# PEER layer of a hybrid decoder step: 224 instead of 256 prompt tokens served by row fetches, the second tile's 96 tokens spread over 128 partitions

## Chip, cores, metric

One NeuronCore of one Trainium2 chip. The metric is the device time in microseconds of one launch.

## What is computed

One inference step of a one-layer decoder: 512 prompt tokens and 64 sample tokens (8 sequences of 8), D = 2048, all fp32. A modulated norm and a mixer (RG-LRU and gated DeltaNet heads) come first; then the PEER layer, which the change touches:

```python
def block_fn(xb):                                   # xb: tokens x 2048
    qry = (xb @ p['peer_wq']).reshape(PEER_BLOCK, PEER_HEADS, 2, PEER_HALF)
    s = jnp.einsum('phsd,hsnd->phsn', qry, p['peer_subkeys'])
    ...
    u_rows = p['peer_u'][idx]                       # idx: tokens x 8 x 16, of 16384 experts
    act = jax.nn.gelu(jnp.einsum('phkd,pd->phk', u_rows, xb))
    coef = (gates * act)
    return jnp.einsum('phk,phkd->pd', coef, p['peer_v'][idx])
```

idx are the top 16 of 128 x 128 pairs of keys, for each of 8 heads. peer_u and peer_v have 16384 rows of 2048 (134 MB each). Every token uses 128 rows of each. The outputs are the normed results of all tokens and the new states of the mixer.

## The kernel before

Activations lie transposed: 128 features on the partitions, 16 tiles of features, 576 tokens in the free dimension. Dense products are fp32-like, made of three fp32r products: each weight half (128 x 1024, 512 KB, a raw buffer) is rounded by ScalarE (whi, split_hi, L244), the remainder is made by GpSimd (wlo, split_lo, L248) or, for every fourth half, by VectorE (L253), and TensorE multiplies whi with the high part, whi with the low part and wlo with the high part of the activations. Four whi and four wlo slots stand between; in the PEER stage there are four raw buffers. SP loads the halves (load_half, L238); it waits for the low part of the half four back.

The PEER layer is computed in two ways. The first SPT = 256 prompt tokens (two tiles of 128 on the partitions) are served **by rows**: for tile and slot j (128 = 8 heads x 16), one indirect DMA by GpSimd (fetch, L1804) brings row idx[p, j] of peer_u or peer_v for each of 128 tokens, 128 x 8 KB, into a ring buffer. VectorE (take, L2159) multiplies it with the tile's tokens in PSUM (rows4) and sums (L2169, udot), later multiplies v rows with coef and adds into rows4 (L2182; the first of a tile L2180). That is 2 x 2 x 128 = 512 fetches and takes. The sum over a tile is left in a ring buffer, and from_rows (L2063) transposes both back at the end.

The other DT = 320 tokens are served **densely**: A(g) multiplies all experts' u of group g (512 experts, 32 groups, 8 halves of 24 matmuls) with the 320 tokens (gemm_dense, L263), ScalarE applies gelu (L2117), VectorE multiplies with a gate matrix that is zero where an expert was not chosen (L2191), ScalarE and VectorE split the result (chi L2120, clo L2196), and B(g) multiplies with v (L2095, 8 steps s of 24 matmuls) into two PSUM banks, which VectorE adds to outacc (L2224).

Order. The query stage (from L1548) makes the products with w_q for both sets of tokens (256 + 320 columns, L280), the key scores and top-16 (VectorE), turns the two row tiles over (to_rows) and does A(0) and A(1) early. The gate stage (from L1822) builds the gate matrix for the dense tokens: per eight tokens one one-hot product by VectorE (L1874) and eight by L1898, four-token matmuls (L1849), a copy by ScalarE, and a store to DRAM (gateD, 8 blocks of GB = 40 tokens). GpSimd issues the first RING0 = 4 fetches there. The PEER stage (from L1987) then runs turns of B(2i), A(2i+2), B(2i+1), A(2i+3), i = 0 to 14 (group_turn, L1946), and last_groups (B(30), B(31)). SP, TensorE and ScalarE run these as three loops (groups, L1956) of 4, 4 and 7 turns, with work of ScalarE between them (between_rows); GpSimd and VectorE have them unrolled.

Takes and fetches are placed by hand: one per step s in B, and in A as rows_due (L1978) tells, two per column step c in the first eight turns (the u rows, 32 a turn) and 144 spread over the 56 steps of the last seven (the v rows). next_row fetches up to RING = 6 rows ahead (four in the v half, LAG = 2), after the low half of the same step; in GpSimd's queue each fetch waits for the take that frees its ring buffer. B(31) waits for all takes, then comes from_rows.

Of the kernel before, what the change touches and what calls it, by code (L numbers as in the profile page):

```python
# [14 lines left out]
P = 128  # L15
D = 2048
# [33 lines left out]
PACK = 5 * CW + 4 * NB * PL + 2 * P + NB  # L50
ACT_STEPS_A_TURN = 27
# [10 lines left out]
def constants():  # L62

    c = np.zeros((P, CONSTS), np.float32)
# [9 lines left out]
    c[:, C_IOTA:C_IOTA + P] = np.arange(P)[None, :]  # L74
    return c
# [54 lines left out]
def build(nc, a):  # L130
    stack = ExitStack()
    with stack:
# [51 lines left out]
        gateD = nc.dram_tensor("gateD", [NGB, P, NKEY, GB], F32, kind="Internal").ap()  # L184

# [157 lines left out]
        with nc.Block() as block:  # L343
            @block.sync
            def _(sp):
                sp.dma_start(const[:, :], a["consts"]).then_inc(S.consts, 16)
# [1181 lines left out]
        with ExitStack() as c5:  # L1528
# [23 lines left out]
            with nc.Block() as block:  # L1552
# [31 lines left out]
                def _(pe):  # L1584
# [29 lines left out]
                    def to_rows(tile):  # L1614

                        for kt in range(KT):
                            o = rows4[:, kt * P:(kt + 1) * P]
                            pe.matmul(o, hi_s[:, kt, tile * P:(tile + 1) * P], identr[:, :], start=True, stop=False)
                            m = pe.matmul(o, lo_s[:, kt, tile * P:(tile + 1) * P], identr[:, :], start=False, stop=True)
                        m.then_inc((S.x0t, S.x1t)[tile], 1)  # L1620
# [15 lines left out]
                def _(act):  # L1636
# [38 lines left out]
                    act.copy(xrow[:, :], rows4).then_inc(S.x1c, 1)  # L1675
# [105 lines left out]
        NSLOT = H * TOPK  # L1781
        LAST0 = 3 * NSLOT * NST // 2 - 1
# [3 lines left out]
        for n in range(NSP):  # L1786
            if n == RING0:
                free[0:0] = range(RING0, RING)
# [9 lines left out]
        def fetch(pool, n, taken):  # L1798

            if row_before[n] is not None:  # L1800
                pool.wait_ge(taken, row_before[n] + 1)
            tile, j = n // NSLOT, n % NSLOT
            src = a["u_rows"] if tile < NST else a["v_rows"]
            pool.indirect_dma_start(  # L1804
                out=rings[row_slot[n]][:, :], out_offset=None, in_=src,
                in_offset=bass.IndirectOffsetOnAxis(ap=spi[:, tile % NST, j:j + 1], axis=0)
# [6 lines left out]
        ga = sb("ga", [P, 2, OCT, NKEY], at=at6)  # L1813
        gb = sb("gb", [P, 2, OCT, NKEY], at=at6)
        gst = [sb(f"gst{n}", [P, NKEY, GB], at=at6) for n in range(2)]
        with ExitStack() as c6:
            S = Sems()
            S.tr, S.trev, S.a = sems(c6, "p6_tr", "p6_trev", "p6_a")
            S.b, S.mm, S.ev, S.out0, S.out1 = sems(c6, "p6_b", "p6_mm", "p6_ev", "p6_out0", "p6_out1")
            s_out = [S.out0, S.out1]  # L1820

            with nc.Block() as block:  # L1822
                @block.sync
                def _(sp):
                    with sp.Fori(0, NGB // 4) as i:
# [4 lines left out]
                    for b in range(2):  # L1830
                        sp.wait_ge(s_out[b], 16 + 16 * (NGB // 2))

                @block.tensor
                def _(pe):
                    for k in range(3):
                        for t in range(NCH - NST):
                            pe.transpose(gps[:, k, t * CH:(t + 1) * CH], slots[:, NST + t, k, :], ident)
# [3 lines left out]
                    with pe.Fori(0, NGB // 4) as i:  # L1841
                        for o in range(OCTS):
                            pe.wait_ge(S.a, i * OCTS + (o + 1))
                            pe.wait_ge(S.b, i * OCTS + (o + 1))
                            for q in range(2):
                                bank = 2 * o + q
                                pe.wait_ge(S.ev, i * QUADS + (bank + 1))
                                for t in range(QUAD):
                                    m = pe.matmul(gps[:, bank % 4, t * NKEY:(t + 1) * NKEY],  # L1849
                                                  gb[:, o % 2, q * QUAD + t, :], ga[:, o % 2, q * QUAD + t, :],  # L1850
# [33 lines left out]
                def _(dve):  # L1884
# [7 lines left out]
                    with dve.Fori(0, NGB // 4) as i:  # L1892
                        for o in range(OCTS):
                            dve.wait_ge(S.mm, i * QUADS + (2 * o + 2))
                            second(dve, i, o, S.b)
                            for t in range(OCT):
                                at = bass.ds(i * TURN + (o * OCT + t), 1)
                                m = dve.tensor_scalar(ga[:, o % 2, t, :], const[:, C_IOTA:C_IOTA + NKEY],  # L1898
# [14 lines left out]
        udot = sb("udot", [P, NST, H * TOPK], at=at7)  # L1913
        coef = sb("coef", [P, NST, H * TOPK], at=at7)
        raw2 = sb("raw2", [P, 2, HALF], at=at7)
        raws += [raw2[:, 0, :], raw2[:, 1, :]]
        rings += [sb(f"ring{n}", [P, D], at=at7) for n in range(RING0, RING)]
# [8 lines left out]
        U_TURNS = 2 * (TURNS + 1) // 4  # L1926
        with ExitStack() as c7:
# [5 lines left out]
            S.tr, S.trd = sems(c7, "p7_tr", "p7_trd")  # L1933
            s_gate = [S.gate0, S.gate1]
# [21 lines left out]
            def groups(eng, A, B, between=None):  # L1956

                with eng.Fori(0, U_TURNS // 2) as i:
                    group_turn(A, B, i)
                if between:  # L1960
                    between(0)
                with eng.Fori(U_TURNS // 2, U_TURNS) as i:
                    group_turn(A, B, i)
# [14 lines left out]
            def rows_due(turn, c):  # L1978
# [4 lines left out]
                extra = NSP // 2 - (TURNS - U_TURNS) * 16  # L1983
# [3 lines left out]
            with nc.Block() as block:  # L1987
                @block.sync
                def _(sp):
# [30 lines left out]
                    for g in range(EARLY):  # L2020
                        load_gates(g, g)
                    groups(sp, A, B)
# [376 lines left out]
```

## Time and profile before

| | |
|---|---|
| median of 3 runs | 4352.91 us (4341.21 to 4361.48) |
| the profiled execution | 4352.06 us |
| its span | 4350.1 us |
| PE, DVE, ACT, POOL busy | 86%, 69%, 34%, 47% |
| DMA | 1090.7 MB, mean 251 GB/s |
| mean granted TensorE clock | 0.938 |

PE is TensorE, DVE VectorE, ACT ScalarE, POOL GpSimd, SP the sync engine, PEld the loading of TensorE's weights. PEclk is the granted clock as a share of 2.4 GHz. "Idle before <-X" is idle time of the engine just ahead of an instruction and what ended it. A matmul's own duration includes its way through the array; the distance of two starts is the rate. q0 is the queue of GpSimd's indirect fetches, q1 that of SP's loads, q8 of instructions.

### The profile page before, as it was taken

The page shows a single profiled execution, that of the slowest core. Times are in us where ns is not written, and L with a number is a line of the kernel's source. Part 1 is how long each engine was busy: PE and PEld are TensorE (multiplying, and loading weights), DVE is VectorE, ACT ScalarE, POOL GpSimd, SP SyncE. Part 2 cuts the span into 40 slices and gives each one's busy share as a digit, 9 for nine tenths or more (in the row PEclk, how much of TensorE's full clock was granted, in tenths as well). Part 3 has the DMA queues.
Part 4 walks back from the last instruction along what each step waited for, and adds up shares of the span by engine and source line. Part 5 has one row for each costly group of instructions (what it writes and reads, how often), then busy time and mean ns, then how long its engine had stood idle before and what let it go on. Part 6 is the DMA issues. An engine that isn't in the chain of part 4 may idle for free. (4 is left out here: it accounts for less than half of the span.)

```text
span 4350.1 us, 66268 instructions
## 1 busy us (share of the span) xinstructions
PE 3732.9 (86%) x24298; PEld 3472.8 (80%) x24298; DVE 3014.8 (69%) x4791; ACT 1466.7 (34%) x1882; POOL 2046.8 (47%) x1144
## 2 busy tenths in 40 slices
PE   6877999998896898997678988999988888888887
PEld 3336888988886797997578888889988888887886
DVE  4767645455545214898967777777878888887886
ACT  5665343434443113222322232333332222222222
POOL 2343222222224233334056666677776667666662
PEclk9997999999997898998999999999999999998998
DMA  7981222222222123222389999999999999999994
GB/s 306 355 326 54 84 76 83 73 74 71 72 70 97 51 99 111 73 81 107 161 338 385 383 398 385 389 406 407 414 391 386 397 387 409 386 400 383 402 404 153
DMA packets 253136, 1090.68 MB, mean 251 GB/s; under 512 B 25352, under 2 KB 78856, under 8 KB 172296
## 3 DMA queue, kind: packets, MB, share of 16 engines
q1 hardware_dynamic: 167440, 543.60, 33.6%
q0 software_dynamic: 73728, 536.90, 30.4%
q10 hardware_dynamic: 11776, 7.52, 0.6%
q8 instruction: 132, 2.16, 0.2%
q14 instruction: 60, 0.49, 0.0%
HBM read 1047.54 MB, written 40.40 MB: 250 GB/s over the span
## 5 line engine op out<-in xcount | busy, mean ns | idle before, releaser
L248 POOL TENSOR_TENSOR wlo<-raw,whi 128x1024 fp32r<-128x1024 f32 x551 | 1343.8, 2442 | 1473.6 <-ACT whi L244 1462.9
L244 ACT CAST whi<-raw 128x1024 fp32r<-128x1024 f32 x670 | 696.9, 1049 | 1264.2 <-DMA raw<-in_u 554.4
L263 PE MATMUL gps<-hi_d,whi 128*128 128x320 f32 x2048 | 664.9, 325 | 154.2 <-POOL wlo L248 98.3
L2095 PE MATMUL gps<-chi,whi 128*128 128x320 f32 x2048 | 652.8, 319 | 110.3 <-DVE outacc L2224 82.7
L263 PE MATMUL gps<-lo_d,whi 128*128 128x320 f32 x2048 | 654.6, 320 | 0.0
L263 PE MATMUL gps<-hi_d,wlo 128*128 128x320 f32 x2048 | 653.5, 319 | 0.0
L2095 PE MATMUL gps<-clo,whi 128*128 128x320 f32 x2048 | 642.6, 314 | 0.0
L2095 PE MATMUL gps<-chi,wlo 128*128 128x320 f32 x2048 | 642.6, 314 | 0.0
L2182 DVE SCALAR_TENSOR_TENSOR dps<-ring,coef,dps 128x2048 f32<-128x2048 f32 x252 | 591.9, 2349 | 9.1 <-DMA ring<-in_v_rows,spi 4.2
L2169 DVE CUSTOM_DVE_ANT_0 ring<-ring,dps 128x2048 f32<-128x2048 f32 x256 | 582.2, 2279 | 0.0
L263 PEld LDWEIGHTS gps<-hi_d,whi 128*128 128x128 f32 x2048 | 404.9, 198 | 174.3 <-POOL wlo L248 108.0
L280 PE MATMUL gps<-act_hi,whi 128*128 128x288 f32 x2080 | 485.1, 315 | 37.9 <-POOL act_lo L511 9.5
L2095 PEld LDWEIGHTS gps<-chi,whi 128*128 128x128 f32 x2048 | 394.0, 192 | 130.3 <-DVE outacc L2224 94.5
L280 PE MATMUL gps<-act_hi,wlo 128*128 128x288 f32 x2080 | 453.7, 300 | 0.0
L280 PE MATMUL gps<-act_lo,whi 128*128 128x288 f32 x2080 | 453.2, 300 | 0.0
L1804 POOL DMA_INDIRECT ring<-in_u_rows,spi x256 | 261.0, 1019 | 393.2 <-DVE udot L2169 225.9
L263 PEld LDWEIGHTS gps<-lo_d,whi 128*128 128x128 f32 x2048 | 405.1, 198 | 0.0
L263 PEld LDWEIGHTS gps<-hi_d,wlo 128*128 128x128 f32 x2048 | 404.3, 197 | 0.0
L2095 PEld LDWEIGHTS gps<-clo,whi 128*128 128x128 f32 x2048 | 393.9, 192 | 0.3
L2095 PEld LDWEIGHTS gps<-chi,wlo 128*128 128x128 f32 x2048 | 393.4, 192 | 0.0
L280 PEld LDWEIGHTS gps<-act_hi,whi 128*128 128x128 f32 x2080 | 342.4, 195 | 62.5 <-issue 35.4
L280 PEld LDWEIGHTS gps<-act_lo,whi 128*128 128x128 f32 x2080 | 343.1, 194 | 0.0
(384 smaller groups left out, 5942.4 us busy)
## 6 DMA issues: line engine op xcount, KB each, us to landing
raw<-in_u SPq DMA_DIRECT2D x256, 512.0 KB
raw<-in_v SPq DMA_DIRECT2D x256, 512.0 KB
wada<-in_w_ada SPq DMA_DIRECT2D x96, 1024.0 KB, 6.4
raw<-in_w_in SPq DMA_DIRECT2D x96, 512.0 KB
gateD<-gst SPq DMA_DIRECT2D x8, 2560.0 KB, 7.6
gate<-gateD SPq DMA_DIRECT2D x32, 640.0 KB
raw<-in_w_out SPq DMA_DIRECT2D x32, 512.0 KB
raw<-in_w_q SPq DMA_DIRECT2D x32, 512.0 KB
```

Of the source, the lines that this page charges most:

```text
L244: act.copy(whi[:, k.slot, :], raw_of(k)).then_inc(W.hi, 1)
L248: pool.tensor_tensor(wlo[:, k.slot, :], raw_of(k), whi[:, k.slot, :].bitcast(F32), ALU.subtract).then_inc(W.lo, 1)
L263: m = pe.matmul(gps[:, bank, 0:DT], w, x[:, kt, :], start=(kt == 0 and n == 0), stop=(kt == KT - 1 and n == 2))
L280: m = pe.matmul(gps[:, 2 * pair + th, 0:cols.stop - cols.start], w, parts[th][part][:, kt, cols], start=(kt == 0 and n == 0), stop=(kt == ...
L1804: pool.indirect_dma_start(out=rings[row_slot[n]][:, :], out_offset=None, in_=src, in_offset=bass.IndirectOffsetOnAxis(ap=spi[:, tile % NST ...
L2095: m = pe.matmul(gps[:, 2 + dt, 0:DT], w[:, slot, cols], x[:, buf, c, :], start=(c == 0 and n == 0), stop=(c == NG - 1 and n == 2))
L2169: m = dve.tensor_tensor_reduce(out=got, in0=got, in1=rows4, scale=1.0, scalar=0.0, op0=ALU.mult, op1=ALU.add, accum_out=udot[:, tile, j:j ...
L2182: m = dve.scalar_tensor_tensor(got if j == NSLOT - 1 else rows4, got, by, rows4, ALU.mult, ALU.add)
```

## The change

SPT becomes 224: a first tile of 128 tokens, a second one of TAIL = 96. The second tile's 96 x 128 rows a side are spread over all 128 partitions: of its 128 slots each own token keeps 96, and the other 32 (HELPED) of each are done on the HELP = 32 free partitions, each of which helps SHARE = 3 tokens one after the other. A tile of 96 fetches instead of 128: NU = 128 + 96 = 224 a side, 448 together. The tokens that helpers serve are swapped into partitions 96 to 127 of rows4 twice in the u half; their partial sums of v are stored to DRAM (sumD) twice, read back and added by a matmul with 0/1 matrices (comb) in from_rows. The dense products have 352 tokens instead of 320, the gate stage 8 blocks of 44. The ring has 6 buffers in the v half, the last of them xrow; 5 in the u half. The loops become 4, 3 and 8 turns; the v takes are 88 in the A's of eight turns and the last eight in B(30).

```diff
-SPT = 256
-NST = SPT // P
+SPT = 224
+NST = -(-SPT // P)
+TAIL = SPT - P
+HELP = P - TAIL
+SHARE = TAIL // HELP
-GB = 40
+GB = 44
-RING0 = 4
+RING0 = 3
-NSP = 2 * NST * H * TOPK
+NSLOT = H * TOPK
+HELPED = NSLOT // (SHARE + 1)
+COLS = [NSLOT, NSLOT - HELPED]
+NU = sum(COLS)
+NSP = 2 * NU
...
+        ENDS = [NU + COLS[0] + HELPED * (i + 1) - 1 for i in range(SHARE - 1)]
...
                 def _(sp):
+                    sp.dma_start(xD.rearrange("r i d -> (r i) d"), xrow[0:TAIL, :]).then_inc(S.moved, 16)
+                    sp.dma_start(spiD.rearrange("r (i j) -> (r i) j", i=SHARE),
+                                 spi[0:TAIL, 1, COLS[1]:NSLOT]).then_inc(S.moved, 16)
+                    sp.dma_start(spgD.rearrange("r (i j) -> (r i) j", i=SHARE),
+                                 spg[0:TAIL, 1, COLS[1]:NSLOT]).then_inc(S.moved, 16)
+                    sp.wait_ge(S.moved, 48)
+                    sp.dma_start(xrow[TAIL:P, :], xD[:, 0, :]).then_inc(S.moved, 16)
+                    sp.dma_start(spi[TAIL:P, 1, 0:COLS[1]], spiD).then_inc(S.moved, 16)
+                    sp.dma_start(spg[TAIL:P, 1, 0:COLS[1]], spgD).then_inc(S.moved, 16)
...
-        U_TURNS = 2 * (TURNS + 1) // 4
+        X_TURNS, U_TURNS = COLS[0] // 32, NU // 32
...
-                extra = NSP // 2 - (TURNS - U_TURNS) * 16
+                extra = NU - (TURNS - U_TURNS) * 16 - 8
...
-                        if n < min(due[0] + RING - (LAG if n >= NSP // 2 else 0), NSP):
+                        if n < min(due[0] + (RING - LAG if n >= NU else RING - 1), NSP):
+                            if n == NU:
+                                pool.wait_ge(S.xset, SHARE - 1)
+                            if row_before[n] in ENDS:
+                                i = ENDS.index(row_before[n])
+                                pool.wait_ge(S.taken, ENDS[i] + 2)
+                                pool.dma_start(sumD[i * HELP:(i + 1) * HELP, :],
+                                               rings[row_slot[n]][TAIL:P, :]).then_inc(S.sumout, 16)
+                                pool.wait_ge(S.sumout, i * 16 + 16)
                             fetch(pool, n, S.taken)
                             fetched[0] += 1
+                            for i in range(1, SHARE):
+                                if n == COLS[0] + HELPED * i - HELPED // 2:
+                                    if i == 1:
+                                        pool.wait_ge(S.xt, 1)
+                                    else:
+                                        pool.wait_ge(S.xset, i - 1)
+                                    pool.dma_start(xrow[TAIL:P, :], xD[:, i, :]).then_inc(S.xnext, 16)
+                            if n == NSP - 1:
+                                pool.wait_ge(S.taken, SUMS + 1)
+                                pool.dma_start(sums[0:(SHARE - 1) * HELP, :], sumD).then_inc(S.sums, 16)
...
                         for k in range(8 * n, 8 * n + 8):
-                            for t in range(NST):
-                                o = (k % 8) * SPT + t * P
-                                m = pe.transpose(rows4[:, o:o + P],
-                                                 rings[row_slot[(LAST0, NSP - 1)[t]]][:, k * P:(k + 1) * P], ident)
+                            o, d = (k % 8) * 2 * P, slice(k * P, (k + 1) * P)
+                            pe.transpose(rows4[:, o:o + P], rings[row_slot[LAST0]][:, d], ident)
+                            tail, helped = rows4[:, o + P:o + SPT], (SHARE - 1) * HELP
+                            pe.matmul(tail, rings[row_slot[NSP - 1]][:, d], comb[:, 0, :], start=True, stop=False)
+                            m = pe.matmul(tail, sums[0:helped, d], comb[0:helped, 1, :], start=False, stop=True)
...
+                            elif t and j % HELPED == 0:
+                                dve.wait_ge(S.taken, n)
+                                dve.wait_ge(S.xnext, j // HELPED * 16)
+                                dve.tensor_copy(rows4[TAIL:P, :], xrow[TAIL:P, :]).then_inc(S.xset, 1)
+                                dve.wait_ge(S.xset, j // HELPED)
...
                             if j == 0:
                                 m = dve.tensor_scalar(rows4, got, by, None, ALU.mult)
+                            elif n - 1 in ENDS:
+                                held = rings[row_slot[n - 1]]
+                                dve.tensor_scalar(rows4[TAIL:P, :], got[TAIL:P, :], by[TAIL:P], None, ALU.mult)
+                                m = dve.scalar_tensor_tensor(rows4[0:TAIL, :], got[0:TAIL, :], by[0:TAIL],
+                                                             held[0:TAIL, :], ALU.mult, ALU.add)
                             else:
-                                m = dve.scalar_tensor_tensor(got if j == NSLOT - 1 else rows4, got, by, rows4,
-                                                             ALU.mult, ALU.add)
+                                m = dve.scalar_tensor_tensor(got if n in (LAST0, NSP - 1, *ENDS) else rows4, got, by,
+                                                             rows4, ALU.mult, ALU.add)
```

## Rows read from the trace of the kernel before

**Rows 1.** The page's forty slices of the span (DMA share in tenths; GB/s).
```profile
DMA  7981222222222123222389999999999999999994
GB/s 306 355 326 54 84 76 83 73 74 71 72 70 97 51 99 111 73 81 107 161 338 385 383 398 385 389 406 407 414 391 386 397 387 409 386 400 383 402 404 153
```

**Rows 2.** Windows of the PEER stage: PE, PEld, DVE, ACT, POOL busy, PEclk, DMA share, GB/s.
```profile
2202.60:2246.50 43.90, 38.70 (x248) 37.92 (x249) 32.22 (x44) 11.83 (x14) 26.41 (x16) 0.96 0.94 363
2246.50:2379.80 133.30, 119.53 (x770) 116.70 (x770) 100.53 (x120) 39.80 (x50) 90.88 (x56) 0.96 0.99 388
...
2779.80:2907.60 127.80, 117.58 (x766) 115.05 (x765) 100.34 (x120) 39.49 (x49) 90.40 (x56) 0.97 1.01 401
...
3034.30:3158.90 124.60, 115.75 (x770) 112.58 (x769) 100.34 (x120) 39.94 (x50) 90.83 (x57) 1.00 1.02 414
...
3288.60:3431.40 142.80, 124.08 (x768) 121.69 (x768) 118.67 (x93) 38.70 (x50) 96.29 (x61) 0.92 0.98 392
...
4147.00:4242.30 95.30, 80.27 (x530) 78.95 (x530) 80.81 (x62) 28.03 (x37) 65.16 (x41) 0.96 0.99 403
4242.30:4325.40 83.10, 75.27 (x464) 71.13 (x463) 50.99 (x97) 24.23 (x30) 27.34 (x11) 0.96 0.38 138
```

**Rows 3.** DMA by queue: 3034.3 to 3158.9 us (q0, q1), 2379.8 to 2512.5 us (q8).
```profile
q0 software_dynamic: 4600, 33.49, 65.2%
q1 hardware_dynamic: 6685, 18.08, 37.0%
...
q8 instruction: 9, 0.15, 0.4%
```

**Rows 4.** Timeline of PE: start us, us; 13 and 5 rows left out between.
```profile
2289.81 0.31 PE L2095 MATMUL gps<-chi,whi 128*128 128x320 f32 x1
...
2291.86 0.31 PE L2095 MATMUL gps<-chi,wlo 128*128 128x320 f32 x1
...
1900.07 0.28 PE L280 MATMUL gps<-hi_s,whi 128*128 128x256 f32 x1
...
1900.87 0.28 PE L280 MATMUL gps<-hi_s,whi 128*128 128x256 f32 x1
```

**Rows 5.** Timeline of PE: matmuls ahead of which it sat idle.
```profile
2442.91 0.63 PE L263 MATMUL gps<-hi_d,whi 128*128 128x320 f32 x1 [3.44 <-POOL wlo L248]
2471.88 0.41 PE L2095 MATMUL gps<-chi,whi 128*128 128x320 f32 x1 [3.59 <-DVE clo L2196]
...
3061.79 0.41 PE L2095 MATMUL gps<-chi,whi 128*128 128x320 f32 x1 [1.44 <-DVE outacc L2224]
...
3096.00 0.41 PE L263 MATMUL gps<-hi_d,whi 128*128 128x320 f32 x1 [1.68 <-POOL wlo L248]
...
3324.75 0.41 PE L2095 MATMUL gps<-chi,whi 128*128 128x320 f32 x1 [3.58 <-DVE outacc L2224]
```

**Rows 6.** Groups of instructions by line, VectorE: busy us, mean ns, idle before.
```profile
L2182 DVE SCALAR_TENSOR_TENSOR dps<-ring,coef,dps 128x2048 f32<-128x2048 f32 x252 | 591.9, 2349 | 9.1 <-DMA ring<-in_v_rows,spi 4.2
L2169 DVE CUSTOM_DVE_ANT_0 ring<-ring,dps 128x2048 f32<-128x2048 f32 x256 | 582.2, 2279 | 0.0
...
L2224 DVE TENSOR_TENSOR outacc<-outacc,gps 128x320 f32<-128x320 f32 x512 | 241.8, 482 | 129.6 <-PE gps L2095 107.0 <-issue 22.4
L253 DVE TENSOR_TENSOR wlo<-raw,whi 128x1024 fp32r<-128x1024 f32 x123 | 189.3, 1539 | 0.8 <-ACT whi L244 0.8
```

**Rows 7.** Timeline of PE: the transposes of from_rows, and the key scores.
```profile
4276.11 1.91 PE L2070 MATMUL dps<-const,ring 128*128 128x128 f32 x16
...
1903.27 1.42 PE L1595 MATMUL dps<-keys,qt 128*128 128x128 f32 x10
```

**Rows 8.** DMA issues by line: count, KB each, median us to landing.
```profile
mixD<-kb ACTq DMA_DIRECT2D x8, 288.0 KB, 2.1
```

**Rows 9.** Timeline of VectorE: the gate build's first and last step.
```profile
2054.92 1.25 DVE L1874 TENSOR_TENSOR gb<-pairT,const 128x1024 f32<-128x1024 f32 x1 [10.19 <-ACT valueT L1860]
...
2181.66 2.21 DVE L1898 TENSOR_SCALAR ga<-const,pairT,valueT 128x128 f32<-128x128 f32 x8
```

More of the change, by code:

```diff
@@ L62, in constants @@
 def constants():
-    c = np.zeros((P, CONSTS), np.float32)
+    c = np.zeros((P, CONSTS + 2 * TAIL), np.float32)
     j, i = np.meshgrid(np.arange(P), np.arange(P), indexing="ij")
@@ L74, in constants @@
     c[:, C_IOTA:C_IOTA + P] = np.arange(P)[None, :]
+    own, taken = c[:, CONSTS:CONSTS + TAIL], c[:, CONSTS + TAIL:CONSTS + 2 * TAIL]
+    own[0:TAIL] = np.eye(TAIL)
+    for r in range(HELP):
+        own[TAIL + r, SHARE * r + SHARE - 1] = 1
+        for i in range(SHARE - 1):
+            taken[i * HELP + r, SHARE * r + i] = 1
     return c
@@ L1616, in to_rows @@
                         for kt in range(KT):
-                            o = rows4[:, kt * P:(kt + 1) * P]
-                            pe.matmul(o, hi_s[:, kt, tile * P:(tile + 1) * P], identr[:, :], start=True, stop=False)
-                            m = pe.matmul(o, lo_s[:, kt, tile * P:(tile + 1) * P], identr[:, :], start=False, stop=True)
+                            mine = slice(tile * P, min(tile * P + P, SPT))
+                            o = rows4[0:mine.stop - mine.start, kt * P:(kt + 1) * P]
+                            pe.matmul(o, hi_s[:, kt, mine], identr[:, :], start=True, stop=False)
+                            m = pe.matmul(o, lo_s[:, kt, mine], identr[:, :], start=False, stop=True)
                         m.then_inc((S.x0t, S.x1t)[tile], 1)
@@ L1787, in build @@
             if n == RING0:
-                free[0:0] = range(RING0, RING)
+                free[0:0] = range(RING0, RING - 1)
+            if n == NU:
+                free[0:0] = [RING - 1]
             slot = free.pop(0)
@@ L1812, in build @@
         slotT = [pairT[:, 0, :], pairT[:, 1, :], valueT[:, :]]
-        ga = sb("ga", [P, 2, OCT, NKEY], at=at6)
+        spare_at = sparse_at + RING0 * D * 4
+        assert spare_at + OCT * NKEY * 4 <= after
+        ga = [sb("ga0", [P, OCT, NKEY], at=at6), sb("ga1", [P, OCT, NKEY], at=[spare_at])]
         gb = sb("gb", [P, 2, OCT, NKEY], at=at6)
@@ L1819, in build @@
             S.b, S.mm, S.ev, S.out0, S.out1 = sems(c6, "p6_b", "p6_mm", "p6_ev", "p6_out0", "p6_out1")
+            S.moved, = sems(c6, "p6_moved")
             s_out = [S.out0, S.out1]
@@ L1831, in _ @@
                         sp.wait_ge(s_out[b], 16 + 16 * (NGB // 2))
+                    sp.wait_ge(S.moved, 96)
                 @block.tensor
@@ L1912, in build @@
         chi = sb("chi", [P, 2, NG, DT], F32R, at=at7)
[L1913 to L1917, printed above, removed]
+        level_at = [const_at + C_LEVEL * 4]
+        udot = sb("udot", [P, NST, NSLOT], at=level_at)
+        coef = sb("coef", [P, NST, NSLOT], at=level_at)
+        comb = sb("comb", [P, 2, TAIL], at=level_at)
+        assert level_at[0] <= const_at + C_INCL * 4
+        raws += [sb("raw2", [P, HALF], at=at7)[:, :], sb("raw3", [P, HALF], at=[spare_at])[:, :]]
+        rings += [sb(f"ring{n}", [P, D], at=at7) for n in range(RING0, RING - 1)]
+        rings.append(xrow)
+        SUMS = NSP - 4
+        sums = rings[row_slot[SUMS]]
         at8 = [act_at]
@@ L1925, in build @@
         TURNS = NGRP // 2 - 1
-        U_TURNS = 2 * (TURNS + 1) // 4
+        X_TURNS, U_TURNS = COLS[0] // 32, NU // 32
+        assert X_TURNS * 32 == COLS[0] and U_TURNS * 32 == NU
         with ExitStack() as c7:
@@ L1933, in build @@
             S.tr, S.trd = sems(c7, "p7_tr", "p7_trd")
+            S.comb, S.xnext, S.xset, S.sumout, S.sums = sems(c7, "p7_comb", "p7_xnext", "p7_xset", "p7_sumout", "p7_sums")
             s_gate = [S.gate0, S.gate1]
@@ L1956, in groups @@
             def groups(eng, A, B, between=None):
-                with eng.Fori(0, U_TURNS // 2) as i:
+                with eng.Fori(0, X_TURNS) as i:
                     group_turn(A, B, i)
@@ L1961, in groups @@
                     between(0)
-                with eng.Fori(U_TURNS // 2, U_TURNS) as i:
+                with eng.Fori(X_TURNS, U_TURNS) as i:
                     group_turn(A, B, i)
```

67 lines of the change are left out of this document (43 added, 24 removed).

## The prediction, made blind

> **What bounds the kernel now.** I first read the page's forty slices: from slice 20 on, the DMA engines are over nine tenths busy at 383 to 414 GB/s, up to the last slice [rows 1]. That is the PEER stage, 2202.6 to 4325.4 us. I then cut it into turns of the group loop (two A's, two B's, 768 matmuls) with the windows view, each from one first gelu of an even group to the next [rows 2]. Turns 0 to 3 take (2779.8 - 2246.5)/4 = 133.3 us, turns 4 to 6 (3158.9 - 2779.8)/3 = 126.4, turn 7 the 129.7 up to 3288.6, turns 8 to 13 (the v rows, bar the first steps) (4147.0 - 3288.6)/6 = 143.1. Together 1900.5 us. Then come 95.3 us of last A's and 83.1 of last B's, with DMA share 0.38 in the latter: there TensorE is the bound.
>
> By queue, the quickest u turn moved 33.5 MB of rows and 18.1 MB of dense weights and gates [rows 3], and the view gives 414 GB/s at share 1.02: the DMA is full. But TensorE is close behind. Fifteen matmuls of 320 columns start between 2289.81 and 2291.86, so one every 0.1464 us [rows 4]; 768 of them are 112.5 of the 124.6 us. The rest is gaps [rows 5]: in a quick turn up to 1.7 us each, after an accumulation or a low half that VectorE or GpSimd brought late. In turns 0 to 3 there are waits of 3.4 and 3.6 us, and the granted clock is 0.96 instead of 1.00; in v turns 3.6 us ahead of an accumulation, and 0.92. So in v turns both are at fault: 56 MB to move and, on VectorE, 36.6 row steps of about 2.35 us [rows 6].
>
> **The change, part by part.**
>
> *Fewer rows.* 448 fetches instead of 512. Each is 33.5/32 = 1.05 MB: 67 MB less. At the 392 to 414 GB/s of the turns this is at most 171 us. The turns divide anew: 7 u turns with 32 rows, as now, and 8 v turns with 88/8 + 16 = 27 rows instead of 36.6. A u turn's DMA is unchanged but for the gates, a tenth wider and a small part of the 18.1 MB. A v turn's falls to 28.3 + 18.2 = 46.5 MB, 112 us at 414 GB/s and 119 at 392. VectorE's v turn falls by 9.6 x 2.35 = 22.5 us.
>
> *Wider products.* 352 columns instead of 320. Between 256 and 320 columns the pair of one each takes 0.80/3 = 0.267 us, so 0.120 and 0.146, and 32 columns are 0.0131 us [rows 4]; at 2.4 GHz they are 0.0133, which I take: 0.160 us a matmul. A turn's matmuls take 122.9 us, 10.2 more. VectorE's 32 accumulations and 16 gate steps a turn get 32 elements more, some 48 x 0.03 = 1.5 us. In B it is now 2 x 0.52 + 2.36 + 0.39 (every fourth low half) = 3.8 us a step against TensorE's 24 x 0.160 = 3.84; before 3.7 against 3.51. The gaps that VectorE caused in B are mostly eaten by the longer products.
>
> The Trainium skill (TensorE: Matmul & The Clock Gate, Back-to-back issue gap) gives N/2.4 + 2.5 ns. By that 320 columns would take 135.8 ns, where the row has 146.4; for 352 it gives 149.2 ns and a turn of 114.6 us, and the sum below would come out some 60 us lower. The measurement decides.
>
> *U turns after.* From below the DMA's 125 us and TensorE's 122.9; from above today's turn plus all of 10.2: 143.5 in the first loop, 136.6 in the second. The gaps of a quick turn are now filled by the longer products, but less slack is left to catch up after the 3.4 us waits. I take 136 for the first four and 130 for the other three: 934 us.
>
> *V turns after.* From below 122.9 us, from above today's 143.1. DMA has 6 to 14 us of slack and VectorE 20, so TensorE leads. Its gaps then look like the quick u turn's, less what the longer products hide: 4 us. I take 127, seven whole turns (7 to 13): 889 us. So turns 0 to 13 make 1823 us, **77.5 less** than 1900.5.
>
> *Head and end of the stage.* The 248 matmuls ahead of turn 0 cost 3.3 us more. The 530 of the last A's take 84.8 us plus gaps of 4.5 instead of 95.3: 6 less. In the last B's 384 products cost 5.1 more. from_rows keeps 16 transposes (16 in some 1.8 us) and gets 32 plain fp32 matmuls of 96 columns; ten records (five matmuls) of the key scores with 128 columns take 1.42 us, 0.28 each, so 0.2 to 0.28 here [rows 7]: 7.5 less 1.8, 5.5 more. The last eight takes now lie in B(30), so from_rows waits for one take: some 2 us. **+12.**
>
> *Hand-offs.* In the v half GpSimd twice writes a 256 KB partial sum out and waits until it has landed; behind it in its queue stand low halves and fetches. A 288 KB write lands in 2.1 us when the DMA is quiet [rows 8]; behind four row fetches (1.05 MB each at two thirds of 414 GB/s) it could be 15 to 17 us. Three whi/wlo halves ahead are about 11 us of cover. So 0 to 2 x 17; I take 2 x 5 = **10**. The page DMA: Bandwidth & Descriptors of the Trainium skill (Anatomy of one DMA) puts most of a DMA's fixed 2 us on the receipt of the written memory; the 2.1 us agrees, and it speaks against this wait. In VectorE's queue, two copies of 32 partitions x 2048 and two split first products bring one extra pass each; I take 2.35 us by the full-width row, 4 passes of 9.4 us, of which B's slack and the row lead hide about 6: **+3**. The ring of u rows is five deep, with a fetch still issued about five takes ahead, some 18 us at 3.6 us a take against 1.05 MB x 5 at the queue's 270 GB/s, 19: nothing, or up to 2 us a turn if that cover goes (in my u range). SP's six small moves run beside the gate build: nothing, else the 2.1 us each.
>
> *Gate build.* 44 steps of eight tokens instead of 40. They run from 2054.92 to 2183.87, 3.22 us each, bound by VectorE [rows 9]: **+13**. The three pre-issued rows instead of four leave 1 MB to the stage behind; it is in the counts above.
>
> *Query stage.* Its products are now 224 + 352: per pair between nothing and +3.5 us over all, I take 1. The 384 early products cost 5.1. **+6.**
>
> Sum: 3.3 - 77.5 - 6 + 12 + 10 + 3 + 13 + 6 = **-36 us**. From the profiled execution's 4352.1 us, 0.9 under the median of the runs shown, this gives **4316 us**. Its own range is 4290 to 4345: 2 us a turn either way.
>
> **The rivals.**
>
> *R1, DMA-bound as now, with TensorE just following.* For it: share 0.99 to 1.02 in u turns. Then u turns stay at 133.3 and 126.4, v turns reach 124, hand-offs are hidden: 533 + 379 + 868 = 1780, 120 less; 4263 us. Against it: TensorE would need gaps under 1 us. 0.14.
>
> *R2, slower: TensorE takes over the u turns.* Its gaps there are not DMA slack but the relay VectorE, GpSimd, TensorE, and waiting rows hold GpSimd; then nothing absorbs the 10.2 us, the u turns become 143.5 and 136.6 and the v turns 131: 1901, no gain in the turns: 4394 us. For it: gaps stand in the same places in each turn, and the clock falls after the 3.5 us ones. It decides from 2.6 us a turn above my values. 0.17.
>
> *R3, the two written sums cost their whole queue.* +24: 4340 us. For it: at the point of the write four fetches are queued. 0.13.
>
> *R4, the stall of the first loop spreads.* Turns 0 to 3 alone show 9 instruction packets a turn [rows 3] beside their 3.6 us wait; if the v loop gets these, 7 x 7 us: 4364 us. 0.08.
>
> That it doesn't do what it says is out: the fetches are written out one by one, 448 of them.
>
> **How the numbers follow.** The forecast has 0.48. About 0.5% (22 us) is what a measurement can tell from no change: below 4331 is faster, above 4375 slower. Faster: 0.48 x 0.8 + 0.14 + a third of R3 = 0.57. Slower: R2's upper part, R4's and little else, 0.16. Same: 0.27. The range 4268 to 4388 leaves out the outer halves of R1 and R2.
>
> **What would show it.** Right: 448 row fetches; matmuls of 352 columns 0.160 us apart; v turns of 125 to 130 us at clock 0.98 or more with DMA share about 0.9; u turns of 130 to 136; gate build of 142 us. Wrong: v turns over 133, u turns over 140, or a GpSimd wait of over 12 us ahead of a low half with TensorE idle behind it.

## The result: 4408.6 us, slower by 1.1%

The changed kernel takes 4408.58 us (median of four runs, 4404.55 to 4418.61) against 4355.0 us for the kernel before in the same comparison: a ratio of 1.0114, 95% interval 1.0096 to 1.0133. The forecast was 4316 us, faster. Fewer bytes were moved, and it cost time.

The page of the changed kernel, against [rows 1]:

```profile
span 4406.9 us, 66439 instructions
DMA  7981222222222222223399999999988888788883
GB/s 304 348 322 53 87 77 77 82 73 71 68 66 94 68 98 103 81 64 129 158 363 407 398 395 401 391 384 386 370 318 343 328 335 347 309 343 314 340 333 125
DMA packets 244790, 1030.10 MB, mean 234 GB/s; under 512 B 24777, under 2 KB 78409, under 8 KB 171849
```

60 MB less are moved, 1030.1 MB against 1090.7. But from slice 30 on, in the half of the v rows, the DMA engines are no longer full: 309 to 347 GB/s where they ran at 383 to 409. So the bytes did go, and something else kept the pace. The windows, cut as in [rows 2] (one u turn, two v turns, the last B's):

```profile
2394.20:2524.40 130.20, 123.91 (x769) 122.43 (x768) 102.06 (x120) 40.00 (x48) 88.49 (x57) 1.00 1.01 401
3473.50:3611.60 138.10, 127.64 (x768) 125.47 (x766) 97.65 (x83) 39.33 (x49) 85.10 (x50) 0.98 0.85 334
3611.60:3750.60 139.00, 127.91 (x768) 125.61 (x768) 97.83 (x83) 39.29 (x48) 87.80 (x52) 0.98 0.85 335
4274.10:4382.80 108.70, 96.87 (x512) 88.61 (x512) 68.21 (x104) 24.41 (x30) 31.46 (x16) 0.91 0.44 160
```

A v turn with DMA share 0.85, VectorE busy for 98 us, GpSimd for 88, and matmuls of 122.9 us still lasts 138 to 139. Nothing in the row of busy times fills it. The whole run, from one profiled execution each (us; the forecast's 13 us of hand-offs and copies is not in its column):

| part | before | forecast | after |
|---|---|---|---|
| start of the PEER stage | 2202.6 | +19 | +19.0 |
| to the first gelu | 43.9 | 47.2 | 43.6 |
| turns 0 to 6 | 912.4 | 934 | 925.0 |
| turns 7 to 13 | 988.1 | 889 | **988.3** |
| last A's | 95.3 | 89.3 | 95.5 |
| last B's, to the last product | 83.1 | 95 | **108.7** |
| behind them | 24.7 | 24.7 | 24.1 |

Two entries make the result. The v turns gained nothing (99 us off), and the last B's cost 25.6 us instead of 12. The last A's, 6 us shorter in the forecast, stayed as they were. Which waits are in a v turn tells the waits view of that turn (3473.5 to 3611.6):

```profile
PE gps L2169 <- DVE outacc L2311: 5.9, 4, 2.8
PE gps L282 <- DVE wlo L272: 4.5, 2, 2.3
```

Two waits of 2.3 us for a low half of VectorE (L272 is L253 of before) and two of 2.7 and 2.8 us ahead of an accumulation. The second kind is in [rows 5]; the first kind the kernel before had too, in its v turn of 3288.6 to 3431.4:

```profile
PE gps L263 <- DVE wlo L253: 6.2, 2, 3.7
```

VectorE's timeline ahead of the first wait in the changed kernel:

```profile
3481.61 0.53 DVE L2278 TENSOR_TENSOR gps<-gps,gate 128x352 f32<-128x352 f32 x1 [4.41 <-ACT gps L2191]
3482.06 2.35 DVE L2269 SCALAR_TENSOR_TENSOR dps<-ring,coef,dps 128x2048 f32<-128x2048 f32 x1
3484.31 0.52 DVE L2283 TENSOR_TENSOR clo<-gps,chi 128x352 fp32r<-128x352 f32 x1
3484.75 2.38 DVE L272 TENSOR_TENSOR wlo<-raw,whi 128x1024 fp32r<-128x1024 f32 x1
3487.04 2.34 DVE L2269 SCALAR_TENSOR_TENSOR dps<-ring,coef,dps 128x2048 f32<-128x2048 f32 x1
```

and TensorE at its end:

```profile
3487.18 0.43 PE L282 MATMUL gps<-hi_d,whi 128*128 128x352 f32 x1 [2.26 <-DVE wlo L272]
```

GpSimd was at a low half of its own:

```profile
3483.66 2.38 POOL L267 TENSOR_TENSOR wlo<-raw,whi 128x1024 fp32r<-128x1024 f32 x1 [4.13 <-ACT whi L263]
```

VectorE had been **idle for 4.4 us** and stood at the wait for a gelu. Only after it come gate step, take, remainder, and then the low half that TensorE needs one half later. From the gelu's start at 3481.13 to the matmul at 3487.18 are 6.05 us; TensorE has 3.84 us of work for them. VectorE's low half began inside GpSimd's and ended 1.09 us behind it, 2.38 us in all. This relay (gelu, gate step, take, remainder, low half, matmul) is the same whether a turn has 27 rows or 37, since each column step has exactly one take behind the gate step. At the end of A the first accumulation of B stands behind it too. That was theory A.

### The profile page after: what moved, and what is told of

It reads as the page before. It is cut to its first block and busy times, and to the rows that moved or that the text cites. A ratio compares the mean times of both kernels' runs of the same rounds, so it can differ in the third digit from the quotient of the medians.

```text
span 4406.9 us, 66439 instructions
## 1 busy us (share of the span) xinstructions
PE 3879.5 (88%) x24413; PEld 3620.8 (82%) x24413; DVE 2926.0 (66%) x4736; ACT 1476.0 (33%) x1891; POOL 1978.3 (45%) x1085
## 5 line engine op out<-in xcount | busy, mean ns | idle before, releaser
L2169 PE MATMUL gps<-chi,whi 128*128 128x352 f32 x2048 | 680.4, 332 | 95.7 <-DVE outacc L2311 73.1
L282 PE MATMUL gps<-hi_d,whi 128*128 128x352 f32 x2048 | 675.9, 330 | 69.0 <-DVE wlo L272 49.9
L2169 PE MATMUL gps<-chi,wlo 128*128 128x352 f32 x2048 | 670.2, 327 | 0.0
L2169 PE MATMUL gps<-clo,whi 128*128 128x352 f32 x2048 | 668.6, 326 | 0.0
L282 PE MATMUL gps<-hi_d,wlo 128*128 128x352 f32 x2048 | 666.6, 325 | 0.0
L282 PE MATMUL gps<-lo_d,whi 128*128 128x352 f32 x2048 | 665.7, 325 | 0.0
L2249 DVE CUSTOM_DVE_ANT_0 ring<-ring,dps 128x2048 f32<-128x2048 f32 x224 | 509.7, 2280 | 0.1
L2269 DVE SCALAR_TENSOR_TENSOR dps<-ring,coef,dps 128x2048 f32<-128x2048 f32 x177 | 415.6, 2348 | 0.0
L1832 POOL DMA_INDIRECT ring<-in_u_rows,spi x224 | 213.3, 952 | 418.4 <-DVE udot L2249 248.5
L2311 DVE TENSOR_TENSOR outacc<-outacc,gps 128x352 f32<-128x352 f32 x512 | 260.9, 517 | 158.6 <-PE gps L2169 158.5
```

The source lines that it names most:

```text
L282: m = pe.matmul(gps[:, bank, 0:DT], w, x[:, kt, :], start=(kt == 0 and n == 0), stop=(kt == KT - 1 and n == 2))
L1832: pool.indirect_dma_start(out=rings[row_slot[n]][:, :], out_offset=None, in_=src, in_offset=bass.IndirectOffsetOnAxis(ap=spi[:, tile, j:j ...
L2169: m = pe.matmul(gps[:, 2 + dt, 0:DT], w[:, slot, cols], x[:, buf, c, :], start=(c == 0 and n == 0), stop=(c == NG - 1 and n == 2))
L2249: m = dve.tensor_tensor_reduce(out=got, in0=got, in1=rows4, scale=1.0, scalar=0.0, op0=ALU.mult, op1=ALU.add, accum_out=udot[:, t, j:j + 1])
L2269: m = dve.scalar_tensor_tensor(got if n in (LAST0, NSP - 1, *ENDS) else rows4, got, by, rows4, ALU.mult, ALU.add)
L2311: dve.tensor_tensor(out, out, gps[:, 2 + dt, 0:DT], ALU.add).then_inc(S.acc, 1)
```

## The experiments

Times of a turn are from one profiled execution each, means over turns 0 to 6 ("u turns") and 7 to 13 ("v turns"); the changed kernel has 132.1 and 141.2 by this count. Medians without an interval are single runs. Such means move by about 2 us from one execution to the next: the u turns of e2, whose edit touches the v rows alone, took 134.2 us.

**e2: a v half nearly without rows.**

```diff
+            few = 16 if side else P
-                out=rings[row_slot[n]][:, :], ...
+                out=rings[row_slot[n]][0:few, :], ...
```

> The changed kernel, with each v row fetch bringing 16 of the 128 partitions; the other 112 rows are left out, VectorE's takes run over the whole buffer as before. 59 MB x 7 of the fetched v bytes go. Theory A (relay): the v turns stay at 138 to 142 us and the gaps of 2.3 us ahead of the half with VectorE's low part and of 2.7 us ahead of the accumulation stay; the run within 25 us of 4408. Theory B (row supply): v turns fall to about 125 us, the run to about 4300 us.

4407.5 us; v turns 138.7. A v turn:

```profile
3473.00:3612.00 139.00, 128.65 (x779) 126.93 (x778) 99.31 (x85) 39.28 (x48) 87.43 (x52) 0.98 0.58 159
```

Half of the DMA's traffic in this turn is gone (159 GB/s, share 0.58) and the turn is what it was. Row supply is out as the bound of these turns. (The bytes that went are 334 less 159 GB/s over 139 us, 24 MB a turn; the 59 MB of the expectation are wrong.)

**e3: VectorE's low half out of the relay.** In A:

```diff
                             for _ in range(due - 1):
                                 take()
+                            for j in (2 * c + 2, 2 * c + 3):
+                                lo(k.plus(j) if j < 8 else after.plus(j - 8))
                             dve.wait_ge(S.gel, g * NG + (c + 1))
                             gated(g, c, gps[:, c % 2, 0:DT])
                             take()
                             rest(g, buf, c, gps[:, c % 2, 0:DT])
-                            for j in (2 * c + 2, 2 * c + 3):
-                                lo(k.plus(j) if j < 8 else after.plus(j - 8))
```

> The changed kernel, with VectorE's low half in A moved ahead of the wait for gelu, out of the relay. Theory A (relay): the gap of 2.3 us goes, that of 2.7 us falls under 1 us, the half clock behind them goes; v turns of 127 to 131 us, 4300 to 4335 us. Theory C (VectorE's low half waits on something else, such as the whi or raw supply, and moves its wait to another place): within 15 us of 4408.

**4307.7 us, ratio to the kernel before 0.9887 (0.9870 to 0.9904)**: 101 us less than the changed kernel, for two lines moved. u turns 129.9, v turns 130.4. Two turns, a u turn and a v turn, and the waits of the v turn:

```profile
2392.50:2517.20 124.70, 123.98 (x773) 122.88 (x773) 105.67 (x120) 39.86 (x49) 92.42 (x57) 1.00 1.02 412
3437.90:3567.00 129.10, 125.00 (x768) 122.70 (x768) 99.40 (x83) 39.26 (x49) 87.34 (x52) 1.00 0.93 360
```

```profile
PE gps L2169 <- DVE outacc L2311: 2.9, 6, 0.6
PE gps L282 <- POOL wlo L267: 1.3, 2, 0.8
```

No matmul waits for L272 any more, the longest wait for an accumulation is 0.6 us, and the clock is at 1.00. The u turn has both its matmuls (122.9 us) and its 51.3 MB (at 412 GB/s) nearly without a gap. The last A's fell as well, from 95.5 us to 85.3.

**e4: the same edit in the kernel before.**

> The kernel before with the same edit. If its v turns of 143 us are set by the relay, they fall to about 136 us, where 56 MB at 414 GB/s stand: 4355 to about 4310 us. If they are set by the DMA, nothing changes: 4340 to 4360 us.

4344.3 us, ratio 0.9971 (0.9954 to 0.9988), where 4310 was expected for one case and no change for the other: turns 8 to 13 stay at 143.1 us (in the slowest of the eight executions; the small gain of the median was not located). There the relay was not what set the end. Two more runs asked what was.

**e10 and e11: the kernel before, with 16 of 128 partitions in each v fetch (the other v rows left out), without and with the edit of e3.**

```diff
+            few = P if tile < NST else 16
-                out=rings[row_slot[n]][:, :], ...
-                in_offset=bass.IndirectOffsetOnAxis(ap=spi[:, tile % NST, j:j + 1], axis=0)
+                out=rings[row_slot[n]][0:few, :], ...
+                in_offset=bass.IndirectOffsetOnAxis(ap=spi[0:few, tile % NST, j:j + 1], axis=0)
```

> The kernel before, with each v row fetch bringing 16 of 128 partitions (the other v rows are left out; the takes run in full). If the DMA alone sets the v turns of 143 us, they fall below 130 us, the run to about 4260. If the relay alone (gaps of 2.8 and 3.9 us twice a turn, and the half clock behind them) and VectorE's 2.6 takes a column step hold them nearly as high, they fall only to 134 to 141 us, the run to 4290 to 4340.

> Both at once in the kernel before: v row fetches of 16 partitions (the other v rows left out) and VectorE's low half ahead of the gelu wait. Each alone moves little if the two bounds stand at nearly the same height; together the v turns fall to what VectorE (about 119 us busy a turn) and TensorE (112.5 us) allow, 122 to 128 us, the run to about 4240. If VectorE's takes themselves are a third bound, the v turns stay above 132 us.

4310.9 and 4197.3 us. Turns 8 to 13 of the kernel before:

| mean us of turns 8 to 13 | low half behind the relay | ahead of it |
|---|---|---|
| all rows | 143.1 | 143.1 |
| 16 of 128 partitions | 134.5 | 122.1 |

One v turn of each of the latter, cut freely, so that they have 818 and 780 matmuls:

```profile
3560.00:3700.00 140.00, 126.44 (x818) 124.67 (x819) 123.58 (x99) 40.38 (x51) 99.16 (x65) 0.96 0.66 178
```

```profile
3500.00:3625.00 125.00, 116.27 (x780) 114.38 (x780) 118.32 (x97) 39.26 (x49) 96.27 (x62) 1.00 0.73 188
```

This is the table to take from this study. **Two bounds lay on each other**: the rows' transfer at 143, the relay 9 us under it. Taking away the upper one shows the second; taking away the second shows nothing; both together give 21 us a turn.

The waits of TensorE over these six turns show the exchange, first before, then e4, then e10:

```profile
PE gps L263 <- POOL wlo L248: 45.3, 12, 8.0
PE gps L263 <- DVE wlo L253: 32.9, 12, 3.8
```

```profile
PE gps L263 <- POOL wlo L248: 87.3, 13, 8.9
```

```profile
PE gps L263 <- DVE wlo L253: 37.2, 12, 4.3
```

In e4 TensorE waits for GpSimd's low halves what it had waited for L253, since the raw halves land late: ahead of whi, ScalarE waits for them 345 us in e4, 347 in the kernel before, and 16 in e10, where only the relay's waits are left to TensorE.

**e1 and e8: narrower products**, 320 of 352 columns in all PEER matmuls, the last 32 columns left out; e1 in the changed kernel, e8 in e3's. The edit of A's matmul (B's likewise):

```diff
-                    m = pe.matmul(gps[:, bank, 0:DT], w, x[:, kt, :],
+                    m = pe.matmul(gps[:, bank, 0:width], w, x[:, kt, 0:width],
```

> The changed kernel, its dense matmuls of the PEER stage over 320 of the 352 columns; the last 32 columns are left out of these products, all else stays. Theory A (relay): in the v turns TensorE waits for a fixed relay after each gelu (gate step, take, remainder, VectorE's low half), so a turn is the matmuls plus the relay's excess; 24 matmuls are 0.32 us shorter, the two gaps a pair grow by as much: v turns go from 140 to about 131 to 133 us, the run to about 4320 us. Theory B (row supply: 27 fetches a turn and their latency still set the v turns): v turns stay within 2 us of 140, the run above 4380 us.

> The changed kernel with VectorE's low half ahead of the gelu wait, and its PEER matmuls over 320 of 352 columns (the last 32 are left out). With the relay gone the width must show: v turns fall from 129.5 by most of 10.4 us, to 120 to 123, where the DMA (46.5 MB at 392 to 414 GB/s, 112 to 119 us) comes near; u turns stay at 125 to 134, bound by the DMA; the run about 4250 us. Theory E (the width is cheap in itself, and run e1 showed that): v turns stay within 3 us of 129.5, the run above 4285 us.

Neither came out as theory A had it, v turns of 131 to 133 and of 120 to 123 us. e1: 4404.6 us, v turns 137.8, only 3.4 less, and u turns 135.3, 3 more. By its time alone that is what theory B named, which e2 rules out. e8: **4335.4 us, 28 us slower than e3** with its wider products; v turns 129.9, as theory E has it, and u turns 133.7, where E has no reason for it. A v turn of e1 and its waits:

```profile
3487.00:3625.00 138.00, 122.00 (x768) 119.52 (x767) 97.21 (x84) 39.03 (x48) 87.99 (x51) 0.94 0.86 337
```

```profile
PE gps L2169 <- DVE outacc L2311: 7.5, 4, 3.1
PE gps L282 <- DVE wlo L272: 5.2, 2, 2.6
PE gps L282 <- POOL wlo L267: 3.3, 2, 1.9
```

Each wait for the relay is 0.3 us longer, as a fixed relay demands, and two waits for GpSimd are new. Together 16.0 us against 10.4. And the granted clock is 0.94 instead of 0.98: counted in the timeline, 68 of the turn's matmuls start some 0.27 us apart, at the lower level of 1.2 GHz, nearly all in runs of 10 to 14 behind a wait of 1.9 to 3.1 us; in the changed kernel it is 30, in runs behind two of its four waits. That is 7.9 us against 3.7. Of the 10.4 us that the narrower matmuls save, the waits take back 5.6 and the clock 4.2; the turn is 138.0 us, and was 138.1. A u turn of e8:

```profile
2408.07:2541.01 132.94, 120.53 (x773) 118.27 (x774) 105.93 (x120) 39.30 (x49) 92.39 (x57) 0.94 1.00 390
```

The same turn in e3 is 124.7 us at clock 1.00 and 412 GB/s. In e8 TensorE, being faster, runs into two waits of 5.0 and 5.1 us for GpSimd's low half, whose weights come late, and falls to the lower clock. What makes these transfers late by 5 us at a time, when the mean demand is the same, was not settled.

**e7 and e5: the relay shortened otherwise.** e7 leaves the low half in it and moves the take behind it; e5 has GpSimd make all low halves.

```diff
                             gated(g, c, gps[:, c % 2, 0:DT])
-                            take()
                             rest(g, buf, c, gps[:, c % 2, 0:DT])
                             for j in (2 * c + 2, 2 * c + 3):
                                 lo(k.plus(j) if j < 8 else after.plus(j - 8))
+                            take()
```

and e5:

```diff
         def by_dve(k):
-            return k.c >= N_SHARED - 1 and k.slot == 3
+            return False
         def lo_done(k):
...
-            return W.lo, N_SHARED + m // 4 * 3 + m % 4 + 1 + k.i * (k.per // 4 * 3)
+            return W.lo, k.n + 1
```

> The changed kernel, with the take in A moved behind the gate step, the remainder and VectorE's low half, so that the take leaves the relay and the low half stays in it. Theory A (relay): what is left of it is 0.45 gelu + 0.5 gate + 0.45 + 0.5 remainder + up to 2.4 low half = 4.3 us against a half's 3.84, so gaps of about 0.5 us; v turns 129 to 133 us, 4310 to 4340 us. Theory D (only the low half's place matters, because it is slow beside GpSimd's): gaps stay near 2.3 us, above 4380 us.

> The changed kernel, with all low halves made by GpSimd and none by VectorE. Theory A (relay): the gap ahead of the slot-3 half goes; the one ahead of the accumulation at the start of B falls from 2.7 to under 1 us, since the 2.4 us low half is out of VectorE's queue. But GpSimd then has 32 x 2.4 + 27 fetches of 1.0 us = 104 us in a v turn and 32 x 2.4 + 32 = 109 in a u turn, of which waits for takes come on top: u turns may grow to 135 or more. v turns 128 to 135, the run 4300 to 4400 us. If the v turns stay at 139, the relay is not what holds them.

e7: 4365.7 us, ratio 1.0018 (0.9998 to 1.0038). v turns 132.0, as theory A has it, so the low half's own place is not all. (Its low halves of the v turns also took 1.26 us in the mean, not up to 2.4: none of 48 took over 2 us.) But the u turns went up to 136.0: GpSimd fetches a u row only when the take of the same step has freed its ring buffer, and a later take holds its low halves up (twice 3.1 us of idle TensorE ahead of one). e5: 4315.7 us, v turns 130.5, u turns 130.7.

**e6: the hand-offs** (on top of e3). GpSimd's two stores of partial sums not waited for until the read back; they store 256 KB of another buffer, and the sums are left out.

```diff
-                                pool.dma_start(sumD[i * HELP:(i + 1) * HELP, :],
-                                               rings[row_slot[n]][TAIL:P, :]).then_inc(S.sumout, 16)
-                                pool.wait_ge(S.sumout, i * 16 + 16)
+                                pool.dma_start(sumD[i * HELP:(i + 1) * HELP, :].rearrange("r (k t) -> r k t", t=P),
+                                               hi_d[TAIL:P, :, 0:P].bitcast(F32)).then_inc(S.sumout, 16)
...
                             if n == NSP - 1:
+                                pool.wait_ge(S.sumout, 32)
```

> The changed kernel with VectorE's low half ahead of the gelu wait; GpSimd's two stores of partial sums take their 256 KB from another buffer and are not waited for until the read back (the partial sums themselves are left out). Against the kernel with the waits: if each landing wait costs TensorE 3 to 7 us, the two turns with them fall to the others' 129 us and the run falls by 6 to 14 us to about 4297; if GpSimd's lead hides them, the run stays within 4 us of 4307.

4302.4 us, 5 less than e3: at the edge of what single runs tell, and turn 13, which has the second hand-off, fell from 133.1 to 126.6: its wait of 4.0 us of TensorE for GpSimd's low half is gone. In the changed kernel GpSimd's timeline has the waits:

```profile
3991.59 1.73 POOL L1832 DMA_INDIRECT ring<-in_v_rows,spi  x1 [2.58 <-DMA sumD<-ring]
...
4145.61 0.96 POOL L1832 DMA_INDIRECT ring<-in_v_rows,spi  x1 [2.46 <-DVE dps L2269]
4156.20 0.54 POOL L2090 DMA_DIRECT2D sumD<-ring  x1 [9.63 <-DVE dps L2266]
4159.35 0.99 POOL L1832 DMA_INDIRECT ring<-in_v_rows,spi  x1 [2.60 <-DMA sumD<-ring]
```

2.6 us each for the landing. The 17 us behind four queued fetches did not occur, and were not put to the test either: GpSimd first waits for the take that ends the sum, 9.6 us at the second store (3.8 at the first), and by then the last fetch has long been issued and has landed (4153.2). That wait stands ahead of the store, e6 leaves it in, and the forecast had no term for it.

**e9: the last eight takes in the A's instead of B(30)** (on top of e3).

```diff
-                extra = NU - (TURNS - U_TURNS) * 16 - 8
+                extra = NU - (TURNS - U_TURNS) * 16
```

> The changed kernel with VectorE's low half ahead of the gelu wait, and the last eight v takes moved from B(30) into the A's of the v turns (96 instead of 88 there). In the changed kernel B(30) took 43.5 us against 34.0 before, of which 2.6 is width. If the takes in B(30) and GpSimd's wait for one of them made the other 7, the last B's get 5 to 7 us shorter, the v turns one take longer (within their slack, 0 to 1 us each): 4298 to 4304 us. If the v turns are already full, it is a wash: 4305 to 4312 us.

**4295.0 us, ratio 0.9851 (0.9829 to 0.9873).** The last B's of e3 and of e9:

```profile
4174.00:4281.90 107.90, 95.85 (x513) 87.40 (x513) 65.77 (x103) 24.40 (x30) 31.04 (x17) 0.91 0.44 162
```

```profile
4160.70:4251.50 90.80, 87.52 (x513) 81.06 (x513) 51.14 (x95) 24.41 (x30) 26.39 (x11) 1.00 0.32 117
```

17 us less, more than expected (in e9's fastest execution; its median is 13 us under e3's). B(30) takes 31.4 us instead of 35.5. TensorE no longer waits for the last take ahead of from_rows (4 us in the changed kernel, 6.7 in e3). And the transposes and combining products right behind that wait run at full clock: the first half of from_rows takes 6.7 us instead of 11.7 in e3 and 10.9 in the changed kernel. Its second half takes 6.7 us in all three.

**e12: all u fetches with the first tile's indices** (on top of e3; the second tile's own u rows are left out).

```diff
-                in_offset=bass.IndirectOffsetOnAxis(ap=spi[:, tile, j:j + 1], axis=0)
+                in_offset=bass.IndirectOffsetOnAxis(ap=spi[:, tile if side else 0, j:j + 1], axis=0)
```

> The changed kernel with VectorE's low half ahead of the gelu wait, where all u fetches use the first tile's row indices (the second tile's own u rows are left out, the traffic stays). Turns 4 to 6 take 134 to 137 us against 125 for turns 0 to 2. If the rows' addresses in HBM make the difference, turns 4 to 6 fall to about 126 us; if the order of the work does, they stay at 133 to 137.

4318.1 us; turns 4 to 6 took 135.4, 138.3 and 127.6 us, turns 0 to 2 128.7, 124.6 and 127.8. The addresses are not it. That turns 4 and 5 are 4 to 11 us longer than turns 0 to 2 in every version of the changed kernel with the low half ahead of the gelu wait, while turns 4 to 6 were the quicker ones before, stays open.

**e13: takes and low half ahead of the gelu wait** (on top of e9).

```diff
-                            for _ in range(due - 1):
+                            for _ in range(due):
                                 take()
                             for j in (2 * c + 2, 2 * c + 3):
                                 lo(k.plus(j) if j < 8 else after.plus(j - 8))
                             dve.wait_ge(S.gel, g * NG + (c + 1))
                             gated(g, c, gps[:, c % 2, 0:DT])
-                            take()
                             rest(g, buf, c, gps[:, c % 2, 0:DT])
```

> The changed kernel with both VectorE's takes and its low half in A ahead of the gelu wait, and the last v takes in the A's. The relay after a gelu is then 0.45 gelu + 0.5 gate + 0.45 chi + 0.5 remainder = 1.9 us. If relay is what is left of the gaps (0.4 to 0.9 us ahead of accumulations), and earlier takes free GpSimd's ring waits earlier, v turns go from 129.2 to 125 to 127 us and the run to 4260 to 4285 us. If the takes ahead of the gate step make that late when gelu comes early, the gap only moves: 4290 to 4310 us.

**4282.3 us, ratio 0.9828 (0.9798 to 0.9858)**, the quickest of all and 126 us under the changed kernel; against e9 the intervals overlap. v turns 128.9 instead of 129.8, so what was expected of them (125 to 127) did not come. The rest of the gaps is mostly ahead of accumulations in B, the longest 1.3 to 1.4 us (3.7 us in the turn of 3398 to 3527). That the takes had only changed places is the likely reason, not a shown one.

## Why the prediction was wrong

**Right.** 448 fetches; 0.160 us a matmul; the gate build (2059.91 to 2201.74, 141.8 us, 13 more); the start of the stage at +19. The timeline has ten steps from one matmul to the next between 2241.14 and 2242.74, 0.160 each:

```profile
2241.14 0.32 PE L2169 MATMUL gps<-chi,whi 128*128 128x352 f32 x1
...
2242.74 0.32 PE L2169 MATMUL gps<-clo,whi 128*128 128x352 f32 x1
```

The formula N/2.4 + 2.5 ns of the Trainium skill (TensorE: Matmul & The Clock Gate, Back-to-back issue gap) is given there for the gap of a single matmul, set apart from a stream in which each matmul loads weights, as here; its 149.2 ns for 352 columns lie under the 160 measured.

The u turns, 925.0 against 934, were right in sum only, by two errors that partly cancel: turns 0 to 3 took 130.1, not 136; turns 4 to 6 took 134.9, not 130.

**Wrong, the step that failed:** "V turns after ... TensorE leads. Its gaps then look like the quick u turn's, less what the longer products hide: 4 us." They took 141.2 us, not 127. The gaps of the v turns of before were read as a product of too many rows and too many takes, to go with them. Most of them (those ahead of accumulations and of VectorE's low half, 81 of the 126 us of waits in turns 8 to 13) came from the order of VectorE's instructions, and the change left this order alone. The reading that would have shown it was at hand: in [rows 5] the wait of a v turn ahead of the accumulation is 3.58 us, that of a u turn 1.44, though a column step of either has one take behind the gate step. The chain of a u turn is 0.45 + 0.5 + 2.28 + 0.5 + 1.22 = 4.95 us, 1.44 over the 3.51 of a half. In the v half the take is 2.35, and VectorE's low half 2.38 us where it is begun beside a running low half of GpSimd, which 26 of 48 are. The mean of L253 hid it. By line, u turns and then v turns of the kernel before:

```profile
L253 DVE TENSOR_TENSOR wlo<-raw,whi 128x1024 fp32r<-128x1024 f32 x56 | 68.7, 1227 | 0.0
```

```profile
L253 DVE TENSOR_TENSOR wlo<-raw,whi 128x1024 fp32r<-128x1024 f32 x48 | 90.2, 1878 | 0.0
```

So 0.45 + 0.5 + 2.35 + 0.5 + 2.38 = 6.2 us stand against a half of 3.5 us before and 3.84 after. Two such gaps and two of nearly 3 us a turn (10.4 us), plus 3.7 us of lower clock behind them, are 14 of the 15 us by which the turn of 138.1 us exceeds its matmuls; the forecast had put 4. The last A's hold the same relay, which is why their 6 us did not come either. The relief of the transfer was real, but it lay over a second bound: by the forecast's estimate 67 MB less take the transfer from 143 us a turn to under 120 (46.5 MB at 392 GB/s), while the relay alone keeps 138 to 139 (e2).

**Mis-sized:** the last B's, 12 us forecast, 25.6 measured. from_rows was put at 5.5 us more; it took 17.6 instead of 3.8, since a combining product takes 0.37 us at full clock, not 0.2 to 0.28, and 4.2 us are lower clock behind the wait for the last take. Takes in B(30) were put at 2 us; that wait alone was 4.1, and e9 shows up to 17 with what hangs on them. The hand-offs, 10 us forecast, cost about 5 by e6, and not for the landing alone. And 10.2 us a turn for the wider products is what the matmuls take, not what the width costs: without it e1 and e8 were not quicker by anything near that.

**The rivals.** R2 had the sign, nearly the time (4394), and a relay as its reason, with gaps that recur at the same places. But it put the relay into the u turns, which did not lengthen so (925 against its 984), and had 131 for the v turns, which were 14 us over the forecast. That its time was close is luck. R3 and R4 did not occur. The page DMA: Bandwidth & Descriptors of the Trainium skill (Anatomy of one DMA) puts most of a DMA's fixed 2 us on the receipt; the 2.6 us of a 256 KB store here are of that size, but no run here splits them.

## What to carry to other kernels

Before you price a relief of the busiest resource, list the waits that return at the same place in every turn, and follow one of them link by link through the engines' timelines: a chain that contains a fixed instruction is as long after the change as before. When one removal shows nothing (e4), remove two: what the lower of two bounds costs shows only once the upper one is gone (e11). And where a helper engine makes an operand, let it do so before it waits for the result of the engine that needs the operand.

## What the runs showed of the hardware

The 128 x 1024 subtraction of a low half takes VectorE 1.22 us alone, and also when GpSimd begins the same one during it. Begun while GpSimd's is running, it ends 1.08 to 1.09 us after that one ends, in all 33 cases of the kernel before and all 42 of the changed one, 2.38 us in the median. So it does not share time with GpSimd's, it stands behind it. The takes, with one operand in PSUM, show no such second value: 2.27 to 2.36 us in the kernel before, the changed kernel, e3, e8, e11 and e13.

Narrower matmuls made a kernel slower: e8 with 320 columns 4335.4 us (one run) at a mean clock of 0.937, e3 with 352 columns 4307.7 at 0.955. A half of from_rows, 16 plain fp32 products of 96 columns and 8 transposes, takes 6.7 us at full clock and 10.9 at 0.55 of it. A 256 KB store of GpSimd to DRAM landed in 2.6 us with no fetch outstanding.
